# The end of a two-part mixer worked off by token block: gate and output projections placed between the steps of a recurrence

### Which function is being tuned?

```python
def even_mixer(x, w_in, ...):
    p = x @ w_in
    y_a = rwkv7_mix(p[..., :RWKV_COLS], ...)      # 8 heads of 64, a recurrence over tokens
    y_b = mlstm_mix(p[..., RWKV_COLS:], ...)      # 4 heads of 128: q, k, v, o and two gate rows
    return jnp.concatenate([y_a, y_b], -1) @ w_out

def mlstm_mix(p, ...):
    ...
    h = head_norm(h, hn_g, hn_b, LN_EPS)
    return jax.nn.sigmoid(o) * h

def peer_ffn(x, w_q, sub_k1, sub_k2, u_tab, v_tab):   # per token: 8 heads, 16 experts each
    q = (x @ w_q) ...
    s1, s2 = ...                                       # scores against 128 keys for each half
    eid, gate = ...                                    # top 16 of the 16 x 16 best pairs
    act = gelu(einsum('td,thkd->thk', x, u_tab[eid]))
    return einsum('thk,thkd->td', gate * act, v_tab[eid])

for layer in range(DEPTH):
    x = layer_norm(ALPHA * x + mixer(x, ...), ...)
    x = layer_norm(ALPHA * x + peer_ffn(x, ...), ...)
```

### Which lines change?

- Ahead of the inversion only the two value strips are multiplied, and by token (tokens on the partitions), so that the transposes of the values go. The two gate rows come out of one pass, with the second at partition 32.
- The two strips of the output gates are multiplied in halves between the steps of the first two chunks of the recurrence.
- Norm, turn, gating and mixing of heads are done by block: block 0's while chunks 2 and 3 run. The output projection is done by block too, over all four output strips, which are kept for both blocks (three in the ring, the fourth in a borrowed place). Block 0's first half of it stands between steps of chunk 3.
- Block 0's layer norm, first query, first scores and first group's routing stand ahead of block 1's last half of the projection and its layer norm. The first query strip has a borrowed place and is loaded a second time into the ring for block 1.
- Six gathers (EARLY_ROWS) may go ahead of the end of block 1's projection. The arena's places for the expert ring, keys, queries and scores are laid out anew to permit this.

The core of the diff:

```diff
+GATE_COLS = 32 + MH
...
+RING_PLACES = (2, 3, 4, 8, 9, 0, 1, 5, 6, 7)
+RING, EARLY_ROWS = len(RING_PLACES), 6
...
-    plan += [("mrow_turn", 1), ("mv_turn", 2), ("mx_row", 2), ("qk", 4)]
-    for c in range(NCH):
-        plan += [("y_turn", NB)] * (c == NCH - 1)
-        plan += [("seq_x", 1), ("seq_u", 1)] + ([("seq_s", 1)] if c < NCH - 1 else []) + [("seq_y", 1)]
-        if c < NB:
-            plan.append(("hnum", 2))
-    plan += [("y_turn", NB), ("mix_out", 4)]
-    plan += [("x_turn", 2), ("peer_q", 1), ("x_turn", 2), ("peer_s", 1), ("peer_q", 2), ("peer_s", 1)]
+    plan += [("qk", 4), ("mrow_turn", 1), ("mx_row", 2)]
+    for c in range(NB):
+        plan += [("seq_x", 1), ("seq_u", 1), ("o_in", 1), ("seq_s", 1), ("seq_y", 1), ("hnum", 2)]
+    plan += [("seq_x", 1), ("h_turn", 1), ("seq_u", 1), ("seq_s", 1), ("seq_y", 1), ("y_turn", 1)]
+    plan += [("seq_x", 1), ("h_turn", 1), ("seq_u", 1), ("seq_y", 1), ("mix_out", 2)]
+    plan += [("x_turn", 2), ("peer_q", 1), ("y_turn", 1), ("peer_s", 1), ("mix_out", 2)]
+    plan += [("x_turn", 2), ("peer_q", 2), ("peer_s", 1), ("experts", 2)]
...
+        strips.append((T["l0_w_in_rest"].rearrange("p (k n) -> p k n", k=KT), GATE_COLS, "gates_in", 0))
+        add_strips("l0_w_in", M0 + 2 * MW, M0 + 3 * MW, "v_in", 0, 1)
+        add_strips("l0_w_in", M0 + 3 * MW, M0 + 4 * MW, "o_in", 0, 1)
+        out_strip = len(strips)
+        add_strips("l0_w_out", 0, D, "mix_out", 2, 0.5)
+        query_strip = len(strips)
+        add_strips("l0_peer_wq", 0, STRIP, "peer_q", 0, 1)
...
+        borrowed = {LAST_OUT: cut(28160, KT * STRIP), query_strip: cut(0, KT * STRIP)}
+        in_turn = [i for i in range(len(strips)) if i not in borrowed]
...
-                    if i >= WRING:
-                        await_filled(sp, strips[i - WRING][2], strips[i - WRING][3])
-                    sp.dma_start(wring[:, i % WRING, :, 0:w], src).then_inc(S(f"strip_loaded{i % WRING}"), 16)
+                    if i == LAST_OUT:
+                        await_filled(sp, "inv_d", 4 * len(LEVELS) - 1)
+                    elif i == query_strip:
+                        await_filled(sp, "seq_s", 2)
+                    elif turn_of[i] >= WRING:
+                        before = strips[in_turn[turn_of[i] - WRING]]
+                        await_filled(sp, before[2], before[3])
+                    sp.dma_start(strip_buffer(i)[:, :, 0:w], src).then_inc(strip_loaded(i), 16)
...
+                    if g == EARLY_ROWS:
+                        await_filled(pool, "mix_out", 3)
...
+                def value_strip(t):
+                    w = next_strip(pe)
+                    ps = claim(pe, "v_in", t)
+                    for b in range(NB):
+                        for k in range(KT):
+                            last = mm(ps[:, b * STRIP:(b + 1) * STRIP], xT[:, k, b * P:(b + 1) * P], w[:, k, :],
+                                      start=(k == 0), stop=(k == KT - 1))
+                    done(last, "v_in")
...
-                project(ps[0:MH, 0:SEQ], w, 0, MH)
-                done(project(ps[0:MH, SEQ:2 * SEQ], w, MH, MH), "gates_in")
-                for t in range(4):
-                    w = next_strip(pe)
-                    ps = claim(pe, "vo_in", t)
-                    for q in range(2):
-                        last = project(ps[:, q * SEQ:(q + 1) * SEQ], w, P * q, P)
-                    done(last, "vo_in")
+                done(project(ps[0:GATE_COLS, 0:SEQ], w, 0, GATE_COLS), "gates_in")
+                for t in range(2):
+                    value_strip(t)
...
+                gate_strips = [None, None]
+                def gate_half(t, q):
+                    if q == 0:
+                        gate_strips[t] = next_strip(pe)
+                    ps = claim(pe, "o_in", t)
+                    last = project(ps[:, q * SEQ:(q + 1) * SEQ], gate_strips[t], P * q, P)
+                    if q == 1:
+                        done(last, "o_in")
...
+                pe.wait_ge(S("inv_d_taken"), 4 * len(LEVELS))
+                for c in range(NB):
+                    chunk_x(c)
+                    gate_half(c, 0)
+                    chunk_u(c)
+                    gate_half(c, 1)
+                    chunk_state(c)
+                    chunk_y(c)
+                    if c == 0:
+                        pe.wait_ge(S("v_in_taken"), 2)
+                    values(c)
+                chunk_x(2)
+                turn_heads("h_turn", h_tok, 0, "h_normed")
+                chunk_u(2)
+                chunk_state(2)
+                chunk_y(2)
+                turn_heads("y_turn", y_tok, 0, "y_normed")
+                out_strips = [next_strip(pe) for _ in range(4)]
+                def project_out(b, tiles, ks, first, end):
+                    for i in tiles:
+                        ps = claim(pe, "mix_out", 2 * b + i)
+                        for q in range(2):
+                            for k in ks:
+                                last = mm(ps[:, q * STRIP:(q + 1) * STRIP], yT[:, k, b * P:(b + 1) * P],
+                                          out_strips[2 * i + q][:, k, :], start=first and (q, k) == (0, ks[0]),
+                                          stop=end and (q, k) == (1, ks[-1]), skip_group_check=True)
+                        if end:
+                            done(last, "mix_out")
+                m_half, r_half = range(RT, KT), range(0, RT)
+                chunk_x(3)
+                turn_heads("h_turn", h_tok, 1, "h_normed")
                 pe.wait_ge(S("h_mixed"), 1)
-                begun = []
-                for i in range(WRING):
-                    if i == WRING - 1:
-                        for b in range(NB):
-                            turn_heads(2 + b, y_tok, b, "y_normed", 1 + b)
-                    w = next_strip(pe)
-                    ps = claim(pe, "mix_out", i)
-                    project_out(ps, w, range(RT, KT), True, False)
-                    begun.append((ps, w))
+                project_out(0, (0,), m_half, True, False)
+                chunk_u(3)
+                project_out(0, (1,), m_half, True, False)
+                chunk_state(3)
+                chunk_y(3)
                 pe.wait_ge(S("mixed"), 1)
-                for ps, w in begun:
-                    done(project_out(ps, w, range(0, RT), False, True), "mix_out")
-                w = next_strip(pe)
-                done(project_out(claim(pe, "mix_out", WRING), w, range(0, KT), True, True), "mix_out")
+                project_out(0, (0, 1), r_half, False, True)
+                pe.wait_ge(S("h_mixed"), 2)
+                project_out(1, (0, 1), m_half, True, False)
+                turn_normed(0)
+                pe.wait_ge(S("x_turn_taken"), 2)
+                queries(0, next_strip(pe), slice(0, P))
+                turn_heads("y_turn", y_tok, 1, "y_normed")
+                pe.wait_ge(S("keys_loaded"), 16)
+                pe.wait_ge(S("peer_q_taken"), 1)
+                scores(0, 0, [0])
+                pe.wait_ge(S("mixed"), 2)
+                project_out(1, (0, 1), r_half, False, True)
+                turn_normed(1)
+            def turn_normed(b):
+                pe.wait_ge(S("x_normed"), 1 + b)
+                turn_x(2 * b, b)
...
                 pe.wait_ge(S("x_turn_taken"), 4)
-                queries(1, w, slice(P, SEQ))
+                queries(1, next_strip(pe), slice(P, SEQ))
                 queries(2, next_strip(pe), slice(0, SEQ))
                 pe.wait_ge(S("peer_q_taken"), 2)
                 scores(1, 0, [1])
+                ex.pairs(2)
                 for h in range(1, EH):
                     if h < EH - 1:
                         queries(h + 2, next_strip(pe), slice(0, SEQ))
                     pe.wait_ge(S("peer_q_taken"), h + 2)
                     scores(h + 1, h, range(NB))
-                    if h >= HEADS_FIRST - 1:
-                        ex.pairs(2 if h <= HEADS_FIRST else 4)
+                    if h >= 2:
+                        ex.pairs(2 if h <= 3 else 4)
...
+                take_seq_x(0)
+                take_seq_u(0)
+                take_seq_x(1)
+                h_root(1, 0)
+                take_seq_u(1)
+                take_gate(0)
+                take_gate(1)
+                y_root(2, 0)
+                take_seq_x(2)
+                turned("h_turn", 0)
+                take_seq_u(2)
+                h_root(3, 1)
+                turned("y_turn", 0)
+                take_seq_x(3)
+                turned("h_turn", 1)
+                take_seq_u(3)
                 ln_root(0)
+                y_root(4, 1)
                 take_x(0, 0)
                 queries(0, 0, slice(0, P))
+                turned("y_turn", 1)
+                scores(0, 0, [0])
+                gate_exp(0, *FIRST_GROUPS[0])
+                ln_root(1)
                 take_x(2, 1)
...
+                def finish_block(b):
+                    for i in range(2):
+                        x = xres[:, b, i * 512:(i + 1) * 512]
```

(173 more changed lines are left out.)

136 lines of the change are left out of this document (49 added, 87 removed).

### What did one profiled run look like?

How to read it: one execution, slowest core, us unless ns; L and a number is a source line. 1 busy time by engine, 2 the same in 40 slices (tenths; PEclk the granted TensorE clock), 3 DMA queues, 4 the chain that set the end, 5 groups by cost and what they waited for, 6 DMA issues and landing times.

```text
span 1777.7 us, 18617 instructions
## 1 busy us (share of the span) xinstructions
PE 1538.4 (87%) x6020; PEld 921.1 (52%) x6020; DVE 1062.2 (60%) x2499; ACT 604.7 (34%) x1759; POOL 576.6 (32%) x561
## 2 busy tenths in 40 slices
PE   8999988999877778998899978998999968777776
PEld 7779977764322225763456525663457523222222
DVE  1584634577888875334556447665556468874444
ACT  1434411233333333227532323346632323332222
POOL 2000000244444442233432442334432444443441
PEclk9999958999999999999999999999999999999999
DMA  6222003899999999999999999999999999999996
GB/s 250 96 74 93 1 1 111 342 411 427 426 427 427 426 427 422 427 426 427 427 424 425 421 427 425 427 426 427 427 382 426 397 426 427 427 427 427 427 427 275
DMA packets 92063, 638.32 MB, mean 359 GB/s; under 512 B 11072, under 2 KB 13120, under 8 KB 15424
## 3 DMA queue, kind: packets, MB, share of 16 engines
q0 software_dynamic: 73728, 536.90, 71.8%
q1 hardware_dynamic: 18240, 100.24, 14.4%
HBM read 636.05 MB, written 1.05 MB: 358 GB/s over the span
## 4 chain that ended last, share of the span: by engine, by line
PE 52%; DMA 34%; ACT 6%; DVE 6%; issue 3%; POOL 1%; ACTq 0%; SPq 0%; POOLq 0%; DVEq 0%
DMA arena<-l_peer_uv,arena 33%; PE psum L905 22%; PE psum L587 14%; PE psum L886 5%; DVE arena L1715 3%; PE psum L764 2%; PE psum L809 1%; PE psum L680 1%; PE psum L670 1%; PE psum L679 1%; ACT L1202 1%; POOL arena L554 1%; ACT arena L1207 1%; ACT early L1215 1%; ACT arena L1215 1%
## 5 line engine op out<-in xcount | busy, mean ns | idle before, releaser
L554 POOL DMA_INDIRECT arena<-l_peer_uv,arena x512 | 563.4, 1100 | 1089.3 <-PE psum L905 828.9
L1715 DVE CUSTOM_DVE_ANT_0 arena<-arena,xres 128x1024 f32<-128x1024 f32 x512 | 619.3, 1223 | 406.5 <-DMA arena<-l_peer_uv,arena 400.9
L905 PE MATMUL psum<-arena,early 128*128 128x512 f32 x1024 | 477.6, 611 | 99.8 <-ACT early L1215 96.4
L905 PE MATMUL psum<-arena 128*128 128x512 f32 x1024 | 474.5, 608 | 95.7 <-ACT arena L1215 92.2
L905 PEld LDWEIGHTS psum<-arena,early 128*128 128x128 f32 x1024 | 189.4, 193 | 359.5 <-issue 200.4
L905 PEld LDWEIGHTS psum<-arena 128*128 128x128 f32 x1024 | 189.1, 192 | 354.8 <-issue 210.4
L587 PE MATMUL psum<-xT,wring 128*128 128x128 f32 (+2 forms) x1856 | 295.9, 319 | 12.5 <-DMA wring<-l_w_in 8.2
L587 PEld LDWEIGHTS psum<-xT,wring 128*128 128x128 f32 (+1 forms) x1856 | 268.5, 191 | 51.6 <-issue 21.1
L1202 ACT ACTIVATE arena<-arena 128x2 f32<-128x2 f32 x256 | 52.0, 203 | 595.4 <-DVE arena L1715 595.1
L1030 ACT COPY arena<-psum 128x256 f32<-128x256 f32 (+2 forms) x138 | 62.5, 472 | 220.8 <-PE psum L587 117.3
L1207 ACT ACTIVATE arena<-arena 128x1 f32<-128x1 f32 x512 | 123.3, 287 | 23.8
(11 more groups left out here) (236 smaller groups left out, 1142.7 us busy)
## 6 DMA issues: line engine op xcount, KB each, us to landing
wring<-l_w_in SPq DMA_DIRECT2D x47, 1024.0 KB
wring<-l_peer_wq SPq DMA_DIRECT2D x24, 1024.0 KB
wring<-l_w_out SPq DMA_DIRECT2D x12, 1024.0 KB
arena<-l_peer_uv,arena POOLq DMA_INDIRECT x512
ln_par<-l_ln_g SPq DMA_DIRECT2D x6, 512.0 KB
ln_par<-l_ln_b SPq DMA_DIRECT2D x6, 512.0 KB
arena<-l_peer_keys SPq DMA_DIRECT2D x2, 1024.0 KB, 6.9
xT<-x_t SPq DMA_DIRECT2D x1, 1024.0 KB, 4.8
```

Source lines behind the costliest of these rows:

```text
L554: pool.indirect_dma_start(out=ring[:, g % RING, :], out_offset=None, in_=T[f"l{l}_peer_uv"], in_offset=bass.IndirectOffsetOnAxis(ap=eid[:, ...
L905: last = mm(self.ps[c], diag[k % DIAGS], ring[:, g % RING, D + c * 512:D + (c + 1) * 512], start=not self.begun, stop=True, skip_group_che ...
L1715: v.tensor_tensor_reduce(out=u, in0=u, in1=xres[:, self.b, :], scale=1.0, scalar=0.0, op0=ALU.mult, op1=ALU.add, accum_out=hid[:, self.b, ...
```

### How long did it take before?

| what | value |
|---|---|
| time, median of 3 runs | 1779.93 us (1779.08 to 1780.38) |
| the profiled execution: its own time, its span | 1780.13 us, 1777.7 us |
| busy in the span: TensorE, VectorE, ScalarE, GpSimd | 87%, 60%, 34%, 32% |
| mean granted TensorE clock | 0.969 of full speed |
| bytes moved, mean rate | 638.32 MB, 359 GB/s |
| rate in the page's 40 slices of 44 us: slices 1 to 8 | 250, 96, 74, 93, 1, 1, 111, 342 GB/s |
| the same, slices 9 to 39 | 382 to 427 GB/s |

### Faster or slower?

New time over old: 1.0172, so slower.

The changed kernel takes 1811.78 us (median of 4 runs, 1809.9 to 1815.65) against 1780.16 us (4 runs) of the kernel before: ratio 1.0172, 95% interval 1.0155 to 1.0189. It is 31.6 us slower, where 25 us less had been forecast.

A forecast was written before the change was run, and what follows sets the result against it. From the first gather on, transfers at about 427 GB/s were taken to bound the kernel. First gather 28 us earlier, against 2.4 us for the strip loaded twice and small stalls: about 25 us, so 1755 us, 1738 to 1769.

The forecast's parts named there:

- 4 us back from filled gaps: In the recurrence, at half speed for part of its time (granted clock 0.52), filled gaps may return 4 us.
- Less work ahead of the recurrence: Ahead of the inversion, 40 of 80 multiplications go, about 17.4 of 34.8 us; net about 6.5 us, transposes 1.0 more.
- The mixer's end by block brings the first gather forward: At the mixer's end, work done by block takes some 16.6 us off the path; first gather 28 us earlier in all.
- 3 for covered waits: Between recurrence steps, the moved gate strips cover perhaps 3 us of waits for ScalarE.
- 1 for transposes: In the projections ahead of the inversion, dropping the value transposes saves 1.0 us.
- 13.9 for the gate strips: Between recurrence steps, the two gate strips taken from ahead of the inversion come back, costing 13.9 us.
- Every microsecond of that lead is a microsecond at the end: From the first gather (323.3 us) on, the change is worth what it brings that gather forward, provided rows keep flowing.
- 2.4 us for the strip loaded twice: In the transfers, loading the query strip twice costs 2.4 us, 1 MB at 427 GB/s.
- small stalls: In the row traffic, small stalls, since only six rows go ahead of block 1; gain about 25 us, not 28.
- That the DMA stands at a few per cent in the mixer's last stages: In the mixer's last stages, DMA at a few per cent while TensorE carries the chain.
- The strongest way to the other side: Block 0's routing before block 1's norm on VectorE: gathers starve over 30 us, 1790 us; chance of slower overall 0.04.

The follow-up runs named there:

- with the clock kept: The changed kernel with the whole second value strip multiplied twice ahead of the inversion, 7 us more of TensorE; 1772.33 us, ratio 0.9944 against the kernel before.

### Why was the prediction wrong?

**The main cause, which the prediction had no term for.** The change took 17 us of projections away from TensorE ahead of the inversion, and the sum booked that as time won. But the inversion's second products also wait for copies by ScalarE, and these for VectorE's work, which ended at 138.6 us, as before (138.5 us). TensorE stood idle for 4.54 us from 138.6 us, its granted clock fell to 0.50, that is 1.2 GHz, and it stayed there for the whole inversion, until 234.4 us. The inversion took 89.0 us and not 46.7: 42 us lost for 13 us of earlier start, so it ended 29.4 us later, and the kernel became 31.6 us slower. Two kernels show that this is the cause. With useless multiplications put into the idle time, 7 us of them, the inversion took 46.6 us and the changed kernel 1772.3 us, 0.994 of the time before. And in the kernel before, 18 us of the projections left out and nothing else made it 37 us slower, with the same clock of 0.50 and the same 20.48 us a level; its inversion ended 28.7 us later, and the products behind it at the same clock added to that. Half of the useless multiplications, 3.5 us, left 1.09 us of idle time and did not help: the clock fell all the same, and the kernel took 1814.3 us.

The length of the idle time is set, by a reading of the kernel, in part by the order of ScalarE's program. Its copies for the inversion stand behind a wait for VectorE's products of the query and key rows, which end at 138.6 us; VectorE had finished what they copy by 127.7 us. No run moved the copies ahead of that wait.

The prediction did look at the clock: it had read 0.52 in the recurrence, and counted on 4 us back from filled gaps. That part came true in a way (the stretch from 250 to 270 us of the kernel after is at 1.00). It did not ask what gaps arise where work is taken out, ahead of a stage that ran at full clock until then. The Trainium skill says in "TensorE: Matmul & The Clock Gate", Part 1, under "What's actually happening", that the throttled state is the default and that activity releases it. The first half agrees with this trace: the granted clock stood at 0.50 at the end of the 4.54 us without work. On the second half the trace differs: TensorE was busy by its records in all of the 89.0 us of the inversion at 0.50 without getting the clock back, and got it back only at 234.4 us, 2.3 us after its end, among the products of queries and keys. In the kernel before with less work these products came later, and the clock came back among them at 241.9 us.

**Less work ahead of the recurrence: 17.4 us taken out, 7.5 us net.** As work it was sized right (17.7 us of projections left of 34.8). As time it was bounded by the other engines: even with the clock kept the second products of the inversion started only 11.1 us earlier, at 144.95 us, with 7 us of useless work in front of them.

**The mixer's end by block brings the first gather forward.** This mechanism was right. With the clock kept, the first gather came at 294.7 us against 323.3 us, 28.6 us earlier, where 28 us had been summed; but that the total agrees is luck, as two misses cancel. Ahead of the inversion's second products 11.1 us were won, where 17.4 had been counted. From the end of the inversion to the first gather it took 103.2 us and not 120.6, which is 17.4 us won, where the terms of the sum leave 10.7 (16.6 for the end by block, 4 for the clock, 3 for covered waits and 1 for transposes, less 13.9 for the gate strips). No run splits these 6.7 us; the clock is a candidate, as it was 0.53 to 0.70 from 220 to 280 us before, and 0.74 to 1.00 from 200 to 280 us with the clock kept in the inversion.

**Every microsecond of that lead is a microsecond at the end.** This was the second step that failed. With the clock kept, the kernel won 9 us and not 28. Gather by gather, the lead was 28.6 us at the first, 17.7 us at the 17th and 9.9 us at the 37th; from there on it lay between 6.7 and 16.8 us, and it was 9.0 us at the last. So it is lost in the first 36 rows. There TensorE sets the pace: it has the remaining queries and the scores to do beside the rows. In the changed kernel it is busy in 95.00 of 95.00 us from 365 to 460 us, while the transfers drop to 388 GB/s; with the clock kept it is busy in all of the 80 us from 334.74 us on, with the transfers at 316 GB/s in one stretch (first the changed kernel, then the one with the clock kept):

```profile
365.00:460.00 95.00, 95.00 (x354) 63.19 (x353) 66.53 (x204) 30.84 (x99) 31.55 (x29) 1.00 0.96 388
...
354.74:374.74 20.00, 20.00 (x70) 12.30 (x69) 17.33 (x60) 9.72 (x35) 7.56 (x7) 1.00 0.86 316
```

It can start on those queries only once block 1 has been normed and turned, and the change does not bring that closer to the end of the inversion. From the end of the inversion to block 1's turn it takes 108.7 us before, 110.4 us after, and 109.2 us with the clock kept: what block 0 won by going first, block 1 paid by going second. In the changed kernel and its five variants, block 1's turn foretells the end to within 3.1 us:

| kernel | first gather, us against before | block 1's turn (starts before: 311.43 us), us against before | span (before: 1777.7 us), us against before |
|---|---|---|---|
| changed | +13.2 | +31.1 | +31.2 |
| half a strip's useless work added | +15.2 | +33.1 | +34.3 |
| a whole strip's useless work added | -28.6 | -10.6 | -8.1 |
| the same, second profile | -28.2 | -10.3 | -7.2 |
| the same, 2.75 MB less to load | -26.1 | -8.2 | -8.3 |
| the same, rows ahead of queries | -28.6 | -10.6 | -8.7 |

Two other explanations fell: with 2.75 MB less to load when the gathers begin, and with ring places freed up to 15.6 us earlier, the time stayed at 0.994 of the time before. That the pace of TensorE is what remains is read from these six traces and not shown; no run took TensorE's queries away.

**Against it: 2.4 us for the strip loaded twice, and small stalls.** The strip's price is not to be seen, since loading nearly three strips less changed nothing that could be measured. The stalls were put far too low: with the clock kept they took some 19 us of the lead. That the DMA stands at a few per cent in the mixer's last stages holds for the stretch that was read, 240 to 270 us (0.07); from 280 to 300 us of the kernel before it was 0.36 to 0.55, which changes nothing in the outcome.

**The strongest way to the other side** was named as gathers that starve behind a late block 1, at 1790 us. Block 1 is late relative to the first gather, and with the clock kept that came with the loss of 19 of 28.6 us of lead; it did not turn the sign. The clock did.

### What carries over to other kernels?

Before work is taken away ahead of a stage on TensorE, look at what else that stage waits for: if another engine is no earlier, the time won is idle time, and the stage behind it may run at half clock to its end, as here. Check the granted clock by stretch ahead of and inside the stage. Here useless work in that place kept the clock; useful work for it would be one of the two gate strips that were moved away, and the other remedy is to let ScalarE copy earlier. Neither was run. And a lead of the first transfer counts only as far as the engine that consumes the rows is free to follow: lay the issue times of the n-th gather of both kernels side by side, and see at which n the lead is lost.

### What did the runs show of the hardware that was not expected?

- After an idle time of 1.09 us ahead of the inversion's second products the clock fell from 1.00 to 0.50 2.3 us after they had begun. With 4.54 us in the same place and, in the kernel before with less work, 3.21 us in the projections ahead of it, it fell during the idle time. After 0.32 us in the same place (the kernel before) and with no idle time it stayed at 1.00.
- The inversion's second products and what follows them in it ran at either level to their end, with TensorE busy by the records throughout in both: 46.7 and 46.6 us at 1.00 (the kernel before, a whole strip added), 89.0 and 88.75 us at 0.50 (the changed kernel, the kernel before with less work). With half a strip added they began at 1.00, fell to 0.50 after 2.3 us and stayed there.
